# One sigmoid pass per RG-LRU gate, the first gate read one position later

### Which function is being tuned?

```python
def rglru(xc, w_r, b_r, w_i, b_i, lam, h0):
    B, T, W = xc.shape
    xb = xc.reshape(B, T, LRU_BLOCKS, LRU_BD)
    r = jax.nn.sigmoid(jnp.einsum('btnd,nde->btne', xb, w_r).reshape(B, T, W) + b_r)
    i = jax.nn.sigmoid(jnp.einsum('btnd,nde->btne', xb, w_i).reshape(B, T, W) + b_i)
    log_a = (-LRU_C * r.astype(F32)) * jax.nn.softplus(-lam.astype(F32))
    a = jnp.exp(log_a)
    u = jnp.sqrt(-jnp.expm1(2.0 * log_a)) * (i * xc).astype(F32)
    a_cum, h = lax.associative_scan(_lin_combine, (a, u), axis=1)
    h = h + a_cum * h0.astype(F32)[:, None]
    return h, h[:, -1]
```

### What does the change do?

Before, a gate is exp, ln(1 + x) and exp again, in three passes of ScalarE; after, it is one sigmoid pass with the bias as it is (the negation of the bias goes). The first gate's read moves from step 0 to step 1. The decay `l_a` moves from step 1 to step 2, behind the second gate; the first table set named is the sigmoid's. Tanh stays at step 3 and the root at step 4. On VectorE the gate's product with `l_xc` and the inner part of the gelu now stand ahead of the square of `l_a`.

```diff
-            def exp_gate(dst, g):
+            def gate(dst, g):
                 act.wait_ge(l_sum, 2 * n + g + 1)
-                nc.scalar.activation(dst[:].rearrange("p (b n) -> p b n", b=3), psum[:, 3:6, 0:W3], ACT.Exp, scale=-1.0,
-                                     bias=l_bias[:, c:c + 1, 2 * d + g]).then_inc(l_gate, 1)
-                act.wait_ge(l_gate, 2 * n + g + 1)
-            if k == 0:
-                nc.scalar.preload_act_table_set("natural_log_exp_and_others")
+                return nc.scalar.activation(dst[:].rearrange("p (b n) -> p b n", b=3), psum[:, 3:6, 0:W3], ACT.Sigmoid,
+                                            bias=l_bias[:, c:c + 1, 2 * d + g]).then_inc(l_gate, 1)
+            if k == 1:
+                nc.scalar.preload_act_table_set("sigmoid_and_others")
                 if n:
                     act.wait_ge(l_w_ready, n)
-                else:
-                    act.wait_ge(l_rated, 1)
-                exp_gate(l_r, 0)
-                chain.link(nc.scalar.activation(l_r[:, :], l_r[:, :], ACT.Ln, bias=ones[:, 0:1]))
-            elif k == 1:
-                chain.link(nc.scalar.activation(l_r[:, :], l_r[:, :], ACT.Exp, scale=-1.0))
-                if n:
-                    act.wait_ge(l_scanned, n)
-                nc.scalar.activation(l_a[:, :], l_r[:, :], ACT.Exp, scale=l_nrate[:, d, c:c + 1]).then_inc(l_a_ready, 1)
+                gate(l_r, 0)
             elif k == 2:
                 if n:
                     act.wait_ge(l_u, n)
-                exp_gate(l_i, 1)
-                chain.link(nc.scalar.activation(l_i[:, :], l_i[:, :], ACT.Ln, bias=ones[:, 0:1]))
+                gate(l_i, 1)
+                act.wait_ge(l_gate, 2 * n + 2)
+                if n:
+                    act.wait_ge(l_scanned, n)
+                else:
+                    act.wait_ge(l_rated, 1)
+                nc.scalar.activation(l_a[:, :], l_r[:, :], ACT.Exp, scale=l_nrate[:, d, c:c + 1]).then_inc(l_a_ready, 1)
             elif k == 3:
-                nc.scalar.activation(l_i[:, :], l_i[:, :], ACT.Exp, scale=-1.0).then_inc(l_sig, 1)
                 act.wait_ge(l_a_ready, n + 1)
...
-            chain.link(nc.vector.tensor_scalar(l_bias[:, :, :], l_bias[:, :, :], -1.0, None, ALU.mult))
...
+                if d:
+                    gelu_inner(c)
+                dve.wait_ge(l_gate, 2 * n + 2)
+                chain.mark(nc.vector.tensor_tensor(l_i[:, :], l_i[:, :], l_xc[c % 2][:, :], ALU.mult))
                 dve.wait_ge(l_a_ready, n + 1)
                 chain.mark(nc.vector.tensor_tensor(l_w[:, :], l_a[:, :], l_a[:, :], ALU.mult))
-                if d:
-                    gelu_inner(c)
-                dve.wait_ge(l_sig, n + 1)
-                chain.mark(nc.vector.tensor_tensor(l_i[:, :], l_i[:, :], l_xc[c % 2][:, :], ALU.mult))
```

More of the change, by code:

```diff
@@ L3219, in trunk @@
         l_x_in, l_g_in, l_mat_in, l_conv_ready = (sem_of(n) for n in ("l_x_in", "l_g_in", "l_mat_in", "l_conv_ready"))
-        l_sum, l_gate, l_a_ready, l_sig, l_tanh, l_w_ready, l_sqrt = (sem_of(n) for n in ("l_sum", "l_gate", "l_a_ready", "l_sig", "l_tanh", "l_w_ready", "l_sqrt"))
+        l_sum, l_gate, l_a_ready, l_tanh, l_w_ready, l_sqrt = (sem_of(n) for n in ("l_sum", "l_gate", "l_a_ready", "l_tanh", "l_w_ready", "l_sqrt"))
         l_inner, l_gelu_tanh, l_gelu = (sem_of(n) for n in ("l_inner", "l_gelu_tanh", "l_gelu"))
@@ L3360, in lru_step_scalar @@
                     nc.scalar.activation(l_t[:, :], l_t[:, :], ACT.Tanh, scale=GELU_B).then_inc(l_gelu_tanh, 1)
-            else:
+            elif k == 4:
                 act.wait_ge(l_w_ready, n + 1)
```

### What did one profiled run look like?

One profiled execution on the slowest core, in us unless ns is written; L12 is line 12 of the kernel. 1 busy time (PEld: TensorE's weight loads), 2 busy tenths in 40 slices (PEclk: granted clock), 3 DMA queues, 4 the chain that ended last, 5 costly groups with the idle time before them and its releaser, 6 DMA issues.

```text
span 3057.7 us, 41239 instructions
## 1 busy us (share of the span) xinstructions
PE 2875.0 (94%) x16227; PEld 2450.8 (80%) x16227; DVE 1826.6 (60%) x2174; ACT 1242.6 (41%) x2079; POOL 1423.4 (47%) x1005
## 2 busy tenths in 40 slices
PE   5999987999899999999998999989899999999998
PEld 3887766766689999978877887867789999978877
DVE  4200077444668444487877467669868444488886
ACT  2311165676543222233324477645453322233322
POOL 1211064666434444588861122167534444478870
PEclk8999998999999999999999999989999999999999
DMA  5566474000222323333251332242221332332241
GB/s 216 213 227 240 178 212 122 4 1 28 86 83 80 117 89 106 117 117 117 65 173 63 115 123 96 102 144 63 92 100 66 102 117 89 135 117 90 87 179 62
DMA packets 212160, 346.81 MB, mean 113 GB/s; under 512 B 31831, under 2 KB 124031, under 8 KB 205823
## 3 DMA queue, kind: packets, MB, share of 16 engines
q1 hardware_dynamic: 211966, 344.17, 33.1%
HBM read 259.18 MB, written 84.94 MB: 113 GB/s over the span
## 4 chain that ended last, share of the span: by engine, by line
PE 67%; POOL 13%; DVE 9%; ACT 5%; issue 5%; DMA 2%; SPq 0%; POOLq 0%; ACTq 0%; DVEq 0%
PE psum L948 19%; PE psum L1140 9%; PE psum L603 7%; POOL d_slot L1080 6%; PE psum L2892 5%; PE psum L606 4%; PE psum L1245 3%; PE psum L1593 3%; PE psum L1122 2%; PE psum L386 1%; PE psum L2548 1%; PE psum L239 1%; POOL WT L539 1%; PE psum L775 1%; PE psum L2530 1%
## 5 line engine op out<-in xcount | busy, mean ns | idle before, releaser
L1140 PE MATMUL psum<-d_slot 128*128 128x512 f32 x2016 | 465.0, 390 | 11.7 <-DVE yacc L1185 6.8
L1140 PEld LDWEIGHTS psum<-d_slot 128*128 128x128 f32 x2016 | 377.4, 188 | 95.2 <-DVE yacc L1185 8.5
L948 PE MATMUL psum<-AT,w_slot 128*128 128x288 f32 x2688 | 369.0, 296 | 4.8 <-POOL w_slot L913 4.8
L948 PEld LDWEIGHTS psum<-AT,w_slot 128*128 128x128 f32 x2688 | 362.4, 189 | 5.2 <-POOL w_slot L913 5.2
L1080 POOL TENSOR_TENSOR d_slot<-down_a,d_slot 128x512 fp32r<-128x512 f32 x168 | 300.8, 1815 | 71.7 <-ACT d_slot L1071 71.5
L539 POOL TENSOR_TENSOR WT<-RAW,WT 128x1024 fp32r<-128x1024 f32 (+3 forms) x30 | 108.6, 3645 | 424.1 <-ACT WT L528 424.1
L603 PE MATMUL psum<-WT,AT 128*128 128x512 f32 (+1 forms) x1296 | 280.6, 375 | 2.0 <-ACT stage L662 2.0
L948 PE MATMUL psum<-s_hi,w_slot 128*128 128x288 f32 x1344 | 269.1, 295 | 3.3 <-issue 1.7
L603 PEld LDWEIGHTS psum<-WT,AT 128*128 128x128 f32 x1296 | 228.9, 188 | 51.4 <-issue 6.7
L913 POOL TENSOR_TENSOR w_slot<-RAW,w_slot 128x512 fp32r<-128x512 f32 x112 | 156.0, 1404 | 224.0 <-ACT w_slot L909 224.0
L948 PEld LDWEIGHTS psum<-s_hi,w_slot 128*128 128x128 f32 x1344 | 215.4, 188 | 4.2 <-issue 2.1
(11 more groups left out here) (474 smaller groups left out, 5854.5 us busy)
## 6 DMA issues: line engine op xcount, KB each, us to landing
ada_raw<-ada_w SPq DMA_DIRECT2D x20, 2048.0 KB, 7.8
RAW<-ffn_w SPq DMA_DIRECT2D x40, 1024.0 KB, 6.6
hidden<-hid SPq DMA_DIRECT2D x56, 576.0 KB, 3.3
down_a<-hidden SPq DMA_DIRECT2D x48, 512.0 KB, 6.1
RAW<-ffn_w SPq DMA_DIRECT2D x48, 512.0 KB, 7.4
RAW<-w_in_even SPq DMA_DIRECT2D x5, 2048.0 KB, 8.1
RAW<-w_in_odd SPq DMA_DIRECT2D x5, 2048.0 KB, 8.1
mix_x<-x_all SPq DMA_DIRECT2D x18, 512.0 KB, 3.3
```

The lines of the kernel that those rows point to most:

```text
L948: mm = nc.tensor.matmul(psum[:, bank + b, 0:HB], w_slot[p][:, w, k, :], TOKENS[p][x][:, k, b * HB:(b + 1) * HB], start=(begins and k == 0 ...
L1140: mm = nc.tensor.matmul(psum[:, D_RING[q % 3] + pair % 2, :], slot[:, 0, x, k, pair * P:(pair + 1) * P], slot[:, 1, w, k, :], start=(k == ...
```

### How fast was the old version?

| | us |
|---|---|
| median of three runs | 3058.52 (3057.37 to 3062.47) |
| profiled execution, span | 3057.7 |
| TensorE busy | 2875.0 (94%) |
| VectorE busy | 1826.6 (60%) |
| GpSimd busy | 1423.4 (47%) |
| ScalarE busy | 1242.6 (41%) |
| eight gate products of either gate, first and last start of their reads | 1750.5 and 1933.3 |

### What was predicted before the run?

TensorE was taken to bound the stretch that the change touches. New waits of 26.6 us less today's 7.0 gave 19.6 us more, plus some 5.5 for the clock: 3083.5 us predicted, range 3073 to 3097.

### Did it help?

New time over old: 1.0111, so slower.

The kernel after took 3098.48 us, the median of four runs (3093.96 to 3103.16), beside 3060.49 for the kernel before on the same chip: a ratio of 1.0111 (95% interval 1.0092 to 1.0131). It is slower, as forecast. The median lies 15 us above the 3083.5 that was predicted and just above the range's end of 3097; the ratio applied to 3058.52 gives 3092.5, inside the range.

The account below looks back on a forecast made before the run.

Parts of the forecast that it names:

- The mechanism: Odd layer's in-projection: first gate's read comes behind the preceding unit's eviction, so TensorE waits in each of eight rounds; slower 0.91.
- The removed passes: Four ScalarE passes of about 1.2 us per round, some 39 us over eight rounds, worth at most 7.0 us of waits.
- that step of the prediction: ScalarE falls behind only at times, and TensorE then waits for the first gate's read: 7.0 us in six waits.
- The price of an ordinary wait: From the unit's end through eviction, table load and the gate's pass: 3.3 us in each of eight rounds.
- Three loads per round: ScalarE's table loads per round should stay three.
- The term of the waits: TensorE waiting for the first gate's read: eight times 3.3 us is 26.6, less today's 7.0, so 19.6 us more.
- The clock's term: Gate products slowed by a lower clock after a gap: about 0.7 us per gap on average, some 5.5 us.

### Why was the prediction right in kind and too small in size?

**The mechanism was forecast and is the cause.** The prediction said that the first gate's read would now stand behind the eviction of the unit directly ahead of the second gate's product, in all eight rounds, so that TensorE waits for eviction, table load and sigmoid. In the kernel after, TensorE waits for that read eight times, 34.1 us in all, where it waited 7.0 us in six. Two runs settle it. With the sigmoids kept and only the read put back one position the ratio to the kernel before is 1.0 (0.9989 to 1.0011). With the old three passes kept and only the read moved, it is 1.0111 (1.009 to 1.0132), which is the ratio of the whole change. Taken together, the single passes, the sigmoid table, the later decay and VectorE's new order change the time by nothing that these runs can measure.

**The removed passes are worth nothing.** The prediction allowed them at most the old 7.0 us of waits, which it put down to ScalarE falling behind. The numbers here and below are of one stretch of the profile, from the first gate product of the eight rounds to the unit behind the last. With the read put back, ScalarE is busy 100.09 us in it instead of 134.80, and it lasts 184.40 us instead of 184.53. TensorE is the limit there: it is busy for 175 us of them. The old waits stayed too, at 8.2 us in six. Three of them, 1.5 us each, stand where one round's root and the next round's read share a unit: eviction, table load, root, table load and read take 5.5 us in a row, although ScalarE had been idle for 4.5 us ahead of them. These waits come from that chain and not from a backlog, so that step of the prediction was wrong; it cost the forecast nothing, as the waits were only its upper bound for the gain.

**The price of an ordinary wait was right.** The forecast was 3.3 us each, from the unit's end to its eviction (0.3), the eviction (0.5), the table load (1.28) and the gate's pass (1.23). Seven waits are 3.21 to 3.32 us. The Trainium skill, "ScalarE: Activation LUTs", section "What ACT_TABLE_LOAD costs", gives about 1283 ns for a table load, and says that a pass runs at one speed whatever its function; by that rule, one sigmoid is as dear as the exp it replaces. The trace agrees: 1.28 us for each load, 1.22 for the sigmoid and 1.23 for the exp. To each switch the same section adds about 1380 ns of drain, and that the trace does not show: the load starts about 0.02 us after the eviction ends, and the sigmoid about 0.02 us after the load. Three loads per round stayed three, as forecast.

**One wait was missed.** This is the term that was surely too small. The prediction multiplied by eight, as if every eviction came at once. At the fourth round the step one position later lies at the first unit of a new weight group, and there ScalarE's program has the copy of the next group's weights ahead of the eviction. It waited 5.93 us for their transfer and copied for 3.62, and TensorE idled 11.45 us instead of 3.2. With that round's read alone put back, the wait was 1.52 us. The term of the waits was 26.6 us gross and measured 34.1. It was 19.6 net of the old waits and measured 27.1; TensorE's idle time as a whole rose by 25.3, since a wait of 0.9 for weights and one of 0.9 for which the profile names no cause went away.

**The clock's term was right in kind, and its size is not settled.** The prediction took 0.7 us per wait, 5.5 in all. With the change, the same 864 matmuls kept TensorE busy for 186.18 us instead of 175.66, which is 10.5 more, at a granted clock of 0.92 instead of 0.99. Of these, 1.7 do not stand behind one of the eight waits: the very first gate product waits 3.0 us for its input in both kernels, and it and the two units behind it took 12.2 us after and 10.5 before. With the old three passes kept and the read moved, the waits were the same (33.9 us in eight) and TensorE's busy time was only 5.8 us longer. So one execution lies near the forecast and another at twice it. That idling is the cause is shown: when 13 matmuls into an unused bank filled each wait, the product behind took 2.18 us again in seven rounds of eight, the clock was 0.98, and the stretch was 10.9 us shorter than with the change alone.

**The sum.** In the profiled executions, the stretch grew by 25.3 us of idle time (19.6 were forecast) and 10.5 us of slower matmuls (5.5 were forecast), 35.8 together. The medians of the runs differ by 38.0, and their ratio makes 34 of the 3058.52 that the forecast started from. The forecast was 25.

**Left open.** How much clock one wait of this length costs was not settled: in the kernel after, five of the seven products behind waits of 3.2 to 3.3 us were slow, with the old passes three of seven. In whole runs, the gain of the filled waits and that of the fourth round's read put back alone stay within overlapping intervals; they are shown by the traces only.

### What carries over to other kernels?

A reader of a PSUM bank that another engine wants back belongs as far ahead of that engine's next write as the data allows, however short its work has become: a read one position later put eviction, table load and pass into TensorE's path. Before moving a step within an in-order program, list everything that stands ahead of it at the new place, with what that waits for; here one place of eight had a copy behind a transfer. A separation that saves a short wait in some rounds (1.5 us where root and read share a unit) must be weighed against the wait that it makes in all of them (3.2 us).

### What did the runs show of the hardware?

A short idle time of TensorE can cost more than its length. Stretches around the longest wait of the kernel after, each with its length, busy time (and instructions) of PE, PEld, DVE, ACT and POOL, granted clock, DMA share and GB/s:

```profile
1829.00:1837.00 8.00, 8.00 (x47) 6.34 (x44) 3.29 (x3) 2.94 (x3) 0.00 (x0) 1.00 0.27 74
1837.00:1848.40 11.40, 0.00 (x1) 0.00 (x0) 7.94 (x7) 6.50 (x4) 2.93 (x2) 0.60 0.50 174
1848.40:1851.80 3.40, 3.35 (x6) 1.85 (x7) 1.65 (x1) 0.00 (x0) 3.40 (x2) 0.50 0.28 106
1851.80:1853.80 2.00, 2.00 (x9) 1.69 (x8) 1.97 (x2) 0.00 (x0) 2.00 (x2) 0.71 0.00 0
1853.80:1865.00 11.20, 11.20 (x66) 11.20 (x65) 8.91 (x6) 6.83 (x7) 2.09 (x1) 1.00 0.18 60
```

TensorE had been at the full 2.4 GHz (1.00); while it idled the clock fell, the gate product ran at 0.50, which is 1.2 GHz, and took 4.19 us instead of about 2.1, and the units behind it came back to 1.00. After waits of 3.21 us the product took 2.18 us in two rounds of this kernel and 2.81, 3.41 and 3.71 in three others. One product of the kernel before took 3.78 us after a wait of only 2.57, and the first gate product took 2.18 us before and 3.87 after, behind waits of 2.99 and 3.02. So the length of a wait alone does not tell whether the clock falls.
